# The low part of a split weight stream moves from GpSimd to VectorE for eleven slots

### What is the reference?

```python
xn = rms_norm(h, norm_mix_pre[i])
z = xn @ w_in[i]
z_rwkv, z_gla = z[..., :RWKV_IN_WIDTH], z[..., RWKV_IN_WIDTH:]
z_rwkv = z_rwkv + rwkv_mu[i] * (centred_shift(z_rwkv) - z_rwkv)
...
kk = kk * lax.rsqrt(jnp.maximum(jnp.sum(kk * kk, axis=-1, keepdims=True), 1e-24))
k = k * (1.0 + (a - 1.0) * k_a)
b_h = kk * a_h
y = (rwkv7_scan(r_h, heads(decay[:, :, 0]), k_h, v_h, kk, b_h, False)
     + rwkv7_scan(r_h, heads(decay[:, :, 1]), k_h, v_h, kk, b_h, True))
```

### What does the change do?

GpSimd makes the low parts of the first 17 steps only. The other eleven are made by VectorE: one behind the products of each of the eight units, and three behind the last unit. VectorE first waits until GpSimd has made its last one.

```diff
@@ in mixer_inputs, GpSimd
                 w = dense.cursor()
-                for s in range(SLOTS):
+                for s in range(FIRST):
                     w.low(pool, 0, s, SLOTS)
@@ in mixer_inputs, VectorE
                     dve.tensor_tensor_scan(cum[:, u % 2, :], consts("chunk_start"), lw[:, u, :], 0.0,
                                            ALU.mult, ALU.add).then_inc(cumd, 1)
+                    if u == 0:
+                        dve.wait_ge(dense.split, w.slots + FIRST + SPLIT)
                     if u >= 2:
                         dve.wait_ge(stored[u % 2], 16 * (u // 2))
...
                     dve.tensor_tensor(st[:, u % 2, 3, :], z[:, K + c, time], inverse, ALU.mult).then_inc(unit, 1)
+                    w.low(dve, 0, FIRST + u, SLOTS)
+                for s in range(FIRST + 2 * RC, SLOTS):
+                    w.low(dve, 0, s, SLOTS)
```

### What did one profiled run look like?

One profiled execution on the slowest core, in us unless ns is written; L12 is line 12 of the kernel. 1 busy time (PEld: TensorE's weight loads), 2 busy tenths in 40 slices (PEclk: granted clock), 3 DMA queues, 4 the chain that ended last, 5 costly groups with the idle time before them and its releaser, 6 DMA issues. The chain is left out here.

```text
span 3128.4 us, 48977 instructions
## 1 busy us (share of the span) xinstructions
PE 2918.8 (93%) x18460; PEld 2411.1 (77%) x18460; DVE 1784.2 (57%) x2599; ACT 1064.8 (34%) x1666; POOL 1283.0 (41%) x649
## 2 busy tenths in 40 slices
PE   7899889999999999999999999979869967999997
PEld 5677678887888888878888888856769855788775
DVE  1354359965777777057777777763846654333115
ACT  3366233343333333321121211244423444433223
POOL 3522333554444444444444444433344322344442
PEclk9999999999999999999999999989989998999998
DMA  3211222454444644655555555522662101222231
GB/s 120 78 58 55 75 94 78 141 147 131 165 165 164 215 169 169 208 186 197 198 189 187 193 199 195 177 80 76 206 168 54 31 14 54 71 97 94 101 101 68
DMA packets 173745, 404.23 MB, mean 129 GB/s; under 512 B 55344, under 2 KB 55472, under 8 KB 172336
## 3 DMA queue, kind: packets, MB, share of 16 engines
q1 hardware_dynamic: 173616, 402.39, 39.2%
HBM read 318.45 MB, written 83.89 MB: 129 GB/s over the span
## 5 line engine op out<-in xcount | busy, mean ns | idle before, releaser
L158 POOL TENSOR_TENSOR weights_low<-weights_raw,weights_high 128x1024 fp32r<-128x1024 f32 x435 | 1129.2, 2596 | 1597.9 <-ACT weights_high L150 1597.9
L150 ACT ACTIVATE weights_high<-weights_raw 128x1024 fp32r<-128x1024 f32 x435 | 460.7, 1059 | 1638.5 <-PE psum L258 1621.4
L256 PE MATMUL psum<-expert_in_high,weights_high 128*128 128x512 f32 x1152 | 458.3, 398 | 9.0 <-DVE expert_in_low L351 4.5
L257 PE MATMUL psum<-expert_in_low,weights_high 128*128 128x512 f32 x1152 | 449.7, 390 | 0.0
L258 PE MATMUL psum<-expert_in_high,weights_low 128*128 128x512 f32 x1152 | 449.5, 390 | 0.0
L256 PE MATMUL psum<-coefficients_high,weights_high 128*128 128x512 f32 x1024 | 399.6, 390 | 5.9 <-DVE coefficients_low L1211 4.2
L257 PE MATMUL psum<-coefficients_low,weights_high 128*128 128x512 f32 x1024 | 399.3, 390 | 0.0
L258 PE MATMUL psum<-coefficients_high,weights_low 128*128 128x512 f32 x1024 | 399.2, 390 | 0.0
L1211 DVE TENSOR_TENSOR coefficients_low<-activation_in,coefficients_high 128x512 fp32r<-128x512 f32 x128 | 354.9, 2772 | 4.4
L256 PEld LDWEIGHTS psum<-expert_in_high,weights_high 128*128 128x128 f32 x1152 | 217.1, 188 | 57.0 <-issue 9.8
L258 PEld LDWEIGHTS psum<-expert_in_high,weights_low 128*128 128x128 f32 x1152 | 216.9, 188 | 45.4
(11 more groups left out here) (381 smaller groups left out, 4647.5 us busy)
## 6 DMA issues: line engine op xcount, KB each, us to landing
weights_raw<-in_weights SPq DMA_DIRECT2D x437, 512.0 KB, 3.4
expert_activations<-expert_activation SPq DMA_DIRECT2D x128, 256.0 KB, 4.0
coefficient_table<-table_stage SPq DMA_DIRECT2D x8, 4096.0 KB, 13.1
table_group<-coefficient_table SPq DMA_DIRECT2D x128, 256.0 KB, 4.1
activation_in<-expert_activations SPq DMA_DIRECT2D x128, 256.0 KB, 3.7
chunk_b_k_v<-scan_vectors SPq DMA_DIRECT2D x8, 768.0 KB, 5.7
scan_vectors<-scan_stage SPq DMA_DIRECT2D x4, 1280.0 KB, 6.6
scan_vectors<-scan_stage SPq DMA_DIRECT2D x4, 1024.0 KB, 6.1
```

The lines of the kernel that those rows point to most:

```text
L150: act.activation(d.hi[:, m % SPLIT, :], d.raw[:, m % RAW, :], ACT.Copy).then_inc(d.high, 1)
L158: pool.tensor_tensor(d.lo[:, m % SPLIT, :], d.raw[:, m % RAW, :], d.hi[:, m % SPLIT, :].bitcast(F32), ALU.subtract).then_inc(d.split, 1)
L256: pe.matmul(acc, w[0][:, cols], x[0], start=start, stop=False)
L257: pe.matmul(acc, w[0][:, cols], x[1], start=False, stop=False)
```

### How long did it take before?

| what | before |
| --- | --- |
| median time, 3 runs | 3131.69 us (3131.27 to 3133.22) |
| the profiled execution's own time, and its span | 3130.24 us, 3128.4 us |
| busy over the span: PE, DVE, ACT, POOL | 93%, 57%, 34%, 41% |
| first products of the first unit | at 2215.9 us |
| last product of the last unit begins | at 2272.5 us |
| distance from one unit to the next | 7.2 us |
| last weight load of the stage is issued | at 2279.2 us |
| first load of the next stage is issued | at 2288.0 us |
| granted TensorE clock, 2208 to 2274 us, and 2274 to 2298 us | 1.00, 0.64 |
| store of a unit, issue to landing, 1024 KB (four units) and 1280 KB (four units) | 6.1 us, 6.6 us |

### What happened to the run time?

Change in run time: +1.0%.

The kernel with the change takes 3163.23 us (median of 4 runs, 3159.92 to 3165.68), against 3131.48 us before on the same chip: a ratio of 1.0102, 95% interval 1.0088 to 1.0115, or 31.8 us more. The profiled execution took 3159.92 us with a span of 3158.2 us.

The account below looks back on a forecast made before the run. The prediction took VectorE's wait for late stores, not TensorE, to set the pace: +23.4 us for six units, 2.2 saved on the first two, +7.3 at the end, sum +28.5 us. It predicted 3160 us, range 3151 to 3172.

Parts of the forecast that it names:

- The main cause: SyncE's queue: a unit's store, behind a load awaiting the low part, leaves nearly one unit late; VectorE needs it.
- Without the store, the pace: VectorE's chain: product falls from 2.86 to about 0.7 us, low part costs about 1.2; units 6.2 us instead of 7.2.
- The first two units: Units before VectorE needs a store of two units before: they save 2.2 us.
- The six units that wait for a store: From the third unit on: 11.1 to 11.9 us per unit, 68.8 us for six against 45.4, +23.4.
- The sum per unit: VectorE's cycle: 1.25 us to store issue, 6.1 to 6.6 landing, up to 0.4 copy, 2.5 products, 1.2 low part.
- The end of the stage: After the last low part: two more slots (11 us) and the last's high and low (2.3), against 6 us: +7.3.
- a falling clock: TensorE's granted clock falling in its 5 us gaps would lengthen the last slots by up to 11 us more.
- The sum: Whole kernel: +23.4 us for six units, 2.2 saved on the first two, +7.3 at the end: +28.5 us.
- The way to the other side: Stores land within spare time, chain 6.2 us per unit: eight units save 8 us, kernel 3124 us; faster 0.04.

### Why was the prediction right?

The forecast was 3160 us, range 3151 to 3172; measured were 3163.2 us. The main cause is the one it named. The low part of the weights frees a raw buffer, SyncE's next weight load waits for that, and the store of an RWKV unit stands behind this load in SyncE's in-order list. With the low part behind the next unit's products, the store leaves one unit late (13.4 us after its products for the fourth unit, where a store left within 0.1 us before), and VectorE, with two stage buffers, waits for it: 40.1 us of waits in the trace with the change, none before. With the store put ahead of the load and nothing else altered, the kernel took 3131.1 us, as the kernel before (3131.8); with a third stage buffer and the order left alone it took 3131.4 us. With GpSimd keeping its work and the store alone held back, it took 3144.1 us.

Point by point:

- **Without the store, the pace.** The forecast said that one VectorE product, 2.86 us because GpSimd's subtraction ran beside it, would fall to 0.7 and the low part cost 1.2, so that the chain alone would be 6.2 us per unit instead of 7.2. It measured 0.68 and 1.22, and with the store moved ahead six of the seven distances were 6.1 to 6.2 us. Right.
- **The first two units** were to save 2.2 us. To the end of the second one's work it was 9.8 us (2213.69 to the low part's end at 2223.52) against 11.9 before (2215.93 to the end of the products at about 2227.8): 2.1 saved. Right.
- **The six units that wait for a store** were to take 68.8 us, against 45.4. From low part to low part (2223.52 to 2293.95) they took 70.4. The sum per unit had the store's issue 1.25 us after the low part, taken from the 1.23 us between load and store before; but those were a wait for the unit's own products, not a cost of issuing. With the change the issue came 0.9 us after the low part (2258.56 to 2259.44). Its landing was put at 6.1 to 6.6 us and took 6.4 to 7.2, and once 8.1 (2224.39 to 2232.50). The two errors nearly cancel in five of the six units, which are within 0.2 us of the forecast; the landing of 8.1 makes the 1.6 us.
- **The end of the stage.** From the last unit's low part to the last load 13.3 us were forecast, of them 11 for two slots, against 6.0 before. It took 15.3 us (2293.95 to 2309.26). The two us are the granted clock: the first of the two slots ran 7.4 us, not 5.4. The forecast named a falling clock as a possible 11 us outside its sum; it was real and 2 us large at this place. In the six units ahead of it the lower clock cost nothing: the slots behind a wait took 7.4 to 8.6 us, but ScalarE's part was done before VectorE, held by a transfer, came to need it, by 0.3 us at the least (2257.02 to 2257.34).
- **The sum.** In the stage the terms measured -2.1 + 25.0 + 9.3 = +32.2 us where 28.5 were forecast, 1.0 came back where the last stores end, and the rest of the program took 0.8 more. The miss against the forecast is thus the first late landing (1.6 us) and the clock in the last slots (2.0).
- **The way to the other side** gave 3124 us if the stores landed in time. This was mis-sized. With the store out of the way the kernel takes 3131, so the whole change is then worth nothing. The step that failed in it is a term left out. The 8 us for eight units were right: from the first unit's first product to the end of the last unit's work it took 49.2 us instead of 57.3. But two whole slots still follow a low part made behind the last unit: from there to the last load it took 13.7 us instead of 6.0, +7.7. The forecast had this term, +7.3, in its main sum and not in this one; with it the figure would have been about 3131. The 49.2 us hold one distance of 8.6 us among six of 6.1 to 6.2, which the part on the hardware explains.

What remains unsettled is small: why the first late store took 8.1 us to land, where the next ones of its size took 6.4.

### What carries over to other kernels?

Before moving a piece of work to another engine, list who waits for its semaphore, and then what stands behind each waiter in its own in-order list. Here the load that waited was still early enough, the store behind it was not, and two lines of order in the queue that issues transfers were worth 32 us. Where such an order can't be changed, one more buffer takes the wait away as well. The load had little to spare: with the store moved ahead, one weight load reached ScalarE some 0.5 us after TensorE's slot had ended (ScalarE began at 2272.05 us), though TensorE did not wait for it.

### What did the runs show of the hardware?

TensorE's granted clock fell around each of its seven waits with the change (2.84 to 5.28 us), and the slot that follows pays: it took 7.4 to 8.6 us instead of 5.4. Stretches of the trace with the change (us, then busy time and count of PE, PEld, DVE, ACT and POOL, granted clock, DMA share, GB/s):

```profile
2217.50:2222.50 5.00, 4.96 (x12) 3.97 (x13) 3.72 (x7) 1.15 (x2) 0.00 (x0) 0.50 0.55 159
2223.00:2228.00 5.00, 5.00 (x24) 4.11 (x23) 1.65 (x2) 2.27 (x4) 0.00 (x0) 1.00 0.63 207
2294.00:2299.00 5.00, 4.91 (x15) 3.92 (x16) 1.08 (x1) 0.00 (x0) 0.00 (x0) 0.66 0.81 241
2302.00:2307.00 5.00, 4.82 (x22) 3.66 (x20) 1.23 (x1) 1.10 (x3) 0.00 (x0) 1.00 1.06 411
```

TensorE had been idle 4.43 us before 2217.54, and ran the next five us at 0.50, which is 1.2 GHz: 12 products, where the stretch at 1.00, 2.4 GHz, holds 24. Before 2294.09 it had been idle 3.86 us, and the stretch that follows shows 0.66. Behind the shortest wait, 2.84 us before 2258.70, it first ran 1.4 us at 1.00 (2258.70 to 2260.10) and then 3.3 us at 0.50 (2260.20 to 2263.50). In the kernel before, with waits of at most 1.5 us, the clock was 1.00 from 2208 to 2274 us. In the kernel with the store ahead of the load the clock is 0.50 as well from 2220.5 to 2225.5 us, again behind an idle time of 4.43 us, and the slot from 2220.58 ended only at about 2228.7, 8.1 us instead of 5.4. ScalarE waits for that slot before the third unit's exponentials, and this is the distance of 8.6 us.

VectorE waits out GpSimd's subtraction. In the kernel before, the product of `a_then_b` that begins at 2217.14 us lasts 2.88 us, to 2220.02, beside GpSimd's subtraction of 2216.92 to 2219.47; with GpSimd idle the same product takes 0.68. It ends 0.55 us behind GpSimd, as if it had waited the subtraction out. By the Trainium skill, "SBUF — State Buffer", section "Who interferes with whom", a VectorE operation with both inputs in SBUF is blocked for the length of a GpSimd operation that reads SBUF and started first. The trace agrees: the product began 0.22 us behind the subtraction of 2.55 us, and its excess of 2.2 us is nearly all that was left of it. A copy is held up too: in the kernel with GpSimd as before and the store held back, one that takes 0.40 us elsewhere took 1.36 (2247.76 to 2249.12), beside a subtraction that ended at 2248.84.

How long a store takes to land goes with how close behind a weight load it leaves. With the change a store leaves 0.86 us behind a load instead of 1.23, and lands later although the transfer engines are less busy (0.44 to 0.46 of the time between 2208 and 2296 us, against 0.60 to 0.85 before): 6.4 us at the median for 1024 KB instead of 6.1, 8.1 for 1280 KB instead of 6.6, the last of these together with further loads. In the kernel with GpSimd as before and the store held back, the first store leaves 1.23 us behind a load and lands after 6.1 us. The next three, of 1024 KB as well, leave 2.4 to 2.9 us behind a load and land after 4.3 to 4.7; two of 1280 KB leave 2.8 us behind one and land after 5.1 to 5.5. Its second store, with the load ahead of it, in SyncE's queue, and the product that VectorE begins when it has landed:

```profile
2232.04 0.34 SPq L141 DMA_DIRECT2D weights_raw<-in_weights  x1
...
2234.91 0.37 SPq L1650 DMA_DIRECT2D scan_vectors<-scan_stage  x1
```

```profile
2239.25 1.93 DVE L1909 SCALAR_TENSOR_TENSOR scan_stage<-kk,decay_exps 128x512 f32<-128x512 f32 x1 [3.23 <-DMA scan_vectors<-scan_stage]
```

The distances were not varied by themselves, so that they are the cause is not shown. They don't explain the one landing of 8.1 us (2224.39 to 2232.50). There the transfer engines were busy 0.98 of the time from 2228.0 to 2230.0 us, and then only 0.07, at 28 GB/s, until 2232.5: by that share about one of the sixteen was still at work, which is an estimate, and why it was late is open.
